# An encoder block on eight cores: mean squares of x from a second copy of x, and a bias laid out in advance

## What was changed

x is loaded a second time with tokens on partitions, 128 tokens at a time, into x_tok and x1 (the own 128 tokens, which the end of the kernel needed in any case, and which came later in the queue before). These four transfers stand in the queue between IN_QA and IN_QK. ScalarE squares each with a sum along the row, which gives the mean squares directly; GpSimd's squares and sums, ScalarE's squares of x_raw, and the eight matmuls go. The bias comes from memory masked and in its final layout as one transfer of 1 MB, in place of eight of 124 KB, the mask (128 KB) and 24 additions on GpSimd; the early weight loads no longer wait for those. On ScalarE the root and the next splits change places.

```diff
-            for n in range(IN_QA, IN_QK + 2):
+            for n in range(IN_QA, IN_QK):
+                load_piece(n)
+            for t in range(TILES):
+                dst = x_tok[:, t - 1, :] if t else x1[:, :]
+                sp.dma_start(dst, x_in[t * P:(t + 1) * P, :]).then_inc(tok_landed[t], 16)
+            for n in range(IN_QK, IN_QK + 2):
                 load_piece(n)
...
-            sp.dma_start(mask[:, :], mask_c).then_inc(bias_landed, 16)
-
-            sp.wait_ge(x_lo_ready, DT)
-            sp.wait_ge(ssq_ready, 1)
-            for h in range(BH):
-                src = bass.AP(bias_tab.tensor, h * BLEN, [[1, OWN_COLS], [BROW, GH], [1, GH * NZ]])
-                sp.dma_start(bias_raw[:, h, :], src).then_inc(bias_landed, 16)
+
+            sp.wait_ge(x_ms_ready, TILES)
+            sp.dma_start(biasm[:, :, :].rearrange("p h k -> p (h k)"), bias_c).then_inc(bias_landed, 16)
             for n in range(OUT, UP[0]):
                 load_piece(n)
-            sp.dma_start(x1[:, :], x_in).then_inc(own_landed, 16)
...
-                if k == 0:
-                    pe.wait_ge(ssq_ready, 1)
-                    for t in range(TILES):
-                        mm = nc.tensor.matmul(ps[STAT_BANK][:, t:t + 1], ssq[:, tok(t)], ones[:, 0:1],
-                                              start=True, stop=True)
-                    mm.then_inc(stat_done, 1)
...
-                if k % 2:
-                    nc.scalar.activation(x_sq[:, k // 2, :], x_raw[:, k, :], ACT.Square).then_inc(x_sq_ready, 1)
-            splits(IN_QA, IN_QK + 3)
-
-
-            act.wait_ge(stat_done, 1)
-            nc.scalar.activation(x_rms[:, :], ps[STAT_BANK][:, 0:TILES], ACT.Sqrt, bias=eps[:, 0:1],
+            splits(IN_QA, IN_QK)
+            for t in range(TILES):
+                act.wait_ge(tok_landed[t], 16)
+                rows = x_tok[:, t - 1, :] if t else x1[:, :]
+                nc.scalar.activation(rows if t else rt[:, 0, :], rows, ACT.Square,
+                                     accum_out=x_ms[:, t:t + 1]).then_inc(x_ms_ready, 1)
+            split(IN_QK)
+            act.wait_ge(x_ms_ready, TILES)
+            nc.scalar.activation(x_rms[:, :], x_ms[:, :], ACT.Sqrt, bias=eps[:, 0:1],
                                  scale=1.0 / D).then_inc(x_rms_ready, 1)
-            split(IN_QK + 3)
+            splits(IN_QK + 1, IN_QK + 4)
...
-            for k in range(DT):
-                if k % 2:
-
-                    pool.wait_ge(x_sq_ready, k // 2 + 1)
-                    sq = x_sq[:, k // 2, :]
-                else:
-                    pool.wait_ge(x_landed[k], 16)
-                    sq = ssq[:, :] if k == 0 else ssq_part[:, :]
-                    step(nc.gpsimd.tensor_tensor(sq, x_raw[:, k, :], x_raw[:, k, :], ALU.mult))
-                if k:
-                    ins = nc.gpsimd.tensor_tensor(ssq[:, :], ssq[:, :], sq, ALU.add)
...
-            pool.wait_ge(bias_landed, 16 * (1 + BH))
-            for h in range(BH):
-                fwd = bias_raw[:, h, ::-1].rearrange("p (k z) -> p z k", z=NZ)
...
```

More of the change, by code:

```diff
@@ L45 @@
 HALVES = D // BANK
-BROW, BLEN, BPAD = 2 * WC - 1, 480, 7
-NZ = 2 * WC - 1
 QA_COLS = AH * HD
@@ L167, in shape_constants, with bias_layout, encoder_program @@
     rope = np.ascontiguousarray(rope.transpose(2, 0, 1, 3)).reshape(P, 2 * TILES * HD)
[L168 to L178, removed]
+    return rope
+def bias_layout(q, table):
+    own, near = q * OWN_COLS + np.arange(OWN_COLS), core_columns(q)[1]
+    row = np.arange(GH)
+    up_down = row[None, :] - row[:, None] + GH - 1
+    out = np.full((OWN_COLS, GH, BH, WIN // GH, GH), MASKED, np.float32)
+    for i, c in enumerate(own):
+        first = min(max(c - WC // 2, 0), GW - WC)
+        for j, kc in enumerate(near):
+            if first <= kc < first + WC:
+                out[i, :, :, j, :] = table[:, up_down, kc - c + WC - 1].transpose(1, 0, 2)
+    return out.reshape(P, BH * WIN)
+def encoder_program(nc, xT_in, x_in, w_in, bias_c, row_gains, final_gain, qk_gains, w_out, w_up, w_down, rope_c,
+                    ident_c, y_out):
     with ExitStack() as ctx:
@@ L204, in encoder_program @@
         space.close()
-        space = ExitStack()
-        bias_raw = sb("bias_raw", [P, BH, GH * NZ], F32, space)
-        space.close()
         u = sb("u", [P, 2, D])
@@ L226, in encoder_program @@
         space.close()
-        space = ExitStack()
-        x_sq = sb("x_sq", [P, DT // 2, SEQ], F32, space)
-        space.close()
         square = sb("square", [P, 4, BANK])
@@ L244, in encoder_program @@
         out_gain = sb("out_gain", [P, D])
-        ssq = sb("ssq", [P, SEQ])
-        ssq_part = sb("ssq_part", [P, SEQ])
+        qkb_rest = sb("qkb_rest", [P, 3 * BH * HD - D])
         vb = sb("vb", [P, 2, V_COLS])
@@ L251, in encoder_program @@
         kbT_lo = sb("kbT_lo", [P, BH // 2, WIN], F32R)
+        space = ExitStack()
+        x_tok = sb("x_tok", [P, TILES - 1, D], F32, space)
+        space.close()
         biasm = sb("biasm", [P, BH, WIN])
@@ L254, in encoder_program @@
         sB = sb("sB", [P, P_SLOTS, WIN])
-        mask = sb("mask", [P, WIN])
         x1 = sb("x1", [P, D])
@@ L262, in encoder_program @@
         table_load = sb("table_load", [P, 2])
+        x_ms = sb("x_ms", [P, TILES])
         x_rms = sb("x_rms", [P, TILES])
@@ L290, in encoder_program @@
         ident_landed = sem("ident_landed")
-        own_landed = sem("own_landed")
+        tok_landed = [sem(f"tok_landed{t}") for t in range(TILES)]
         out_gain_landed = sem("out_gain_landed")
@@ L302, in encoder_program @@
         pool_step = sem("pool_step")
-        x_sq_ready = sem("x_sq_ready")
-        ssq_ready = sem("ssq_ready")
-        stat_done = sem("stat_done")
+        x_ms_ready = sem("x_ms_ready")
         x_rms_ready = sem("x_rms_ready")
@@ L317, in encoder_program @@
         keys_turned = sem("keys_turned")
-        bias_ready = sem("bias_ready")
         prep_turned = sem("prep_turned")
@@ L441, in load_piece @@
                     sp.wait_ge(w_used, OUT)
-                    sp.wait_ge(bias_ready, 1)
                 elif RING.index(n) >= RAW_SLOTS:
@@ L1022, in row_max @@
                 if h == 0:
-                    dve.wait_ge(bias_ready, 1)
+                    dve.wait_ge(bias_landed, 16)
                 if h >= P_SLOTS:
@@ L1079, in _ @@
             nc.vector.reciprocal(y_rstd[:, 0:1], y_rms[:, 0:1]).then_inc(y_rstd_ready, 1)
-            dve.wait_ge(own_landed, 16)
+            dve.wait_ge(tok_landed[0], 16)
             dve.wait_ge(w_used, OUT + 4)
@@ L1187, in _ @@
             nc.gpsimd.memset(ones[:, :], 1.0).then_inc(ones_ready, 1)
-            step(nc.gpsimd.memset(biasm[:, :, NZ * GH:WIN], MASKED))
-            for k in range(DT):
-                if k % 2:
-                    pool.wait_ge(x_sq_ready, k // 2 + 1)
-                    sq = x_sq[:, k // 2, :]
-                else:
-                    pool.wait_ge(x_landed[k], 16)
-                    sq = ssq[:, :] if k == 0 else ssq_part[:, :]
-                    step(nc.gpsimd.tensor_tensor(sq, x_raw[:, k, :], x_raw[:, k, :], ALU.mult))
-                if k:
-                    ins = nc.gpsimd.tensor_tensor(ssq[:, :], ssq[:, :], sq, ALU.add)
[L1203 to L1206, removed]
             pool.wait_ge(tables_landed, 32)
@@ L1303 @@
     w = {n: np.asarray(inputs[n])[0] for n in ("w_in", "w_out", "w_up", "w_down")}
-    bias = np.asarray(inputs["nat_rel_bias"])[0, :, ::-1, ::-1].reshape(BH, -1)
-    bias = np.pad(bias, ((0, 0), (BPAD, BLEN - BPAD - bias.shape[1])))
+    bias = np.asarray(inputs["nat_rel_bias"])[0]
     out_norm = np.concatenate([np.asarray(inputs["out_norm_a_g"])[0], np.asarray(inputs["out_norm_b_g"])[0]])
@@ L1318 @@
     y_out = nc.dram_tensor("y_out", (P, D), F32, kind="ExternalOutput").ap()
-    encoder_program(nc, dram("xT", [m.T for m in mine]), dram("x_own", [m[0:P] for m in mine]), dram("w_in", w["w_in"]),
-                    dram("bias_tab", bias), dram("row_gains", row_gains), dram("final_gain", final_gain),
-                    dram("qk_gains", qk_gains), dram("w_out", w["w_out"]), dram("w_up", w["w_up"]),
-                    dram("w_down", w["w_down"]), dram("rope_c", [c[0] for c in constants]),
-                    dram("mask_c", [c[1] for c in constants]), dram("ident_c", np.eye(P, dtype=np.float32)), y_out)
+    encoder_program(nc, dram("xT", [m.T for m in mine]), dram("x_rows", mine), dram("w_in", w["w_in"]),
+                    dram("bias_c", [bias_layout(core % quarters, bias) for core in range(CORES)]),
+                    dram("row_gains", row_gains), dram("final_gain", final_gain), dram("qk_gains", qk_gains), dram("w_out", w["w_out"]), dram("w_up", w["w_up"]),
+                    dram("w_down", w["w_down"]), dram("rope_c", constants), dram("ident_c", np.eye(P, dtype=np.float32)), y_out)
     r = run_bass_kernel_spmd(nc, per_core, core_ids=list(range(CORES)))
```

## The computation

```python
h = x * rsqrt(mean(x * x, -1) + 1e-6) * norm_attn_g
proj = h @ w_in                                # 1024 -> 512 + 128 + 128 + 3 * 512
qa, ka = rope(rms(qa, q_norm_g)), rope(rms(ka, k_norm_g))
ya = softmax(qa @ ka.T / 8) @ va               # group A, all 512 keys
yb = softmax(qb @ kb.T / 8 + bias[window]) @ vb   # group B, 128 keys of the window
x = x + concat(rms(ya), rms(yb)) @ w_out
x = x + relu(rms(x) @ w_up) ** 2 @ w_down
y = rms(x) * final_norm_g
```

## Where the time went without the edit

| | before |
|---|---|
| time, median of 3 | 222.97 us (222.67 to 223.25) |
| span of the profiled execution, slowest core | 224.4 us |
| busy: PE, DVE, ACT, POOL | 203.1, 164.1, 143.8, 85.6 us |
| moved by DMA | 52.67 MB, mean 235 GB/s |

### One profiled run, no edit

The page is one execution under the profiler, slowest core; times in us unless marked ns, Lnnn a source line. Parts: engine busy times, 40 slices in busy tenths (PEclk is TensorE's granted clock), DMA queues, the critical chain, the costliest instruction groups (busy, mean ns, idle before and its releaser), DMA issues.

```text
span 224.4 us, 2804 instructions; the slowest of 8 cores (213.4 to 224.4 us)
## 1 busy us (share of the span) xinstructions
PE 203.1 (91%) x980; PEld 167.2 (75%) x980; DVE 164.1 (73%) x189; ACT 143.8 (64%) x222; POOL 85.6 (38%) x74
## 2 busy tenths in 40 slices
PE   6876899995999999999899998299999999999990
PEld 6865788884767888888677876288888888888880
DVE  1699956979486775538989999568758977599421
ACT  3786519935618675797599997067677776875012
POOL 2499160599970004082142409920034000632030
PEclk9999999999699999999999999769888888888886
DMA  6999999999999990048898279928999999990002
GB/s 127 272 297 339 220 329 266 294 232 354 357 243 329 343 298 23 0 108 239 240 307 294 77 204 292 292 103 218 309 273 335 293 348 336 348 320 36 0 3 94
DMA packets 18607, 52.67 MB, mean 235 GB/s; under 512 B 2080, under 2 KB 4768, under 8 KB 18592
## 3 DMA queue, kind: packets, MB, share of 16 engines
q1 hardware_dynamic: 18592, 52.48, 76.6%
HBM read 51.95 MB, written 0.52 MB: 234 GB/s over the span
## 4 chain that ended last, share of the span: by engine, by line
PE 61%; ACT 11%; POOL 11%; DVE 10%; issue 3%; DMA 2%; SPq 1%; ACTq 0%; POOLq 0%
PE ps L493 16%; PE ps L494 14%; PE ps L495 14%; ACT w_hi L772 7%; DVE w_lo L966 5%; PE ps L604 5%; POOL u L1276 4%; DVE x_lo L975 4%; PE ps L588 3%; PE ps L533 2%; DMA x_raw<-xT 2%; PE ps L709 2%; POOL rt L1238 1%; POOL rt L1231 1%; PE ps L537 1%
## 5 line engine op out<-in xcount | busy, mean ns | idle before, releaser
L966 DVE TENSOR_TENSOR w_lo<-w_raw,w_hi 128x1024 fp32r<-128x1024 f32 (+1 forms) x82 | 109.3, 1362 | 16.4 <-ACT w_hi L772 15.7
L772 ACT CAST w_hi<-w_raw 128x1024 fp32r<-128x1024 f32 (+1 forms) x90 | 87.9, 995 | 25.1 <-PE ps L495 12.4
L1276 POOL TENSOR_TENSOR u<-u 128x512 f32<-128x512 f32 x8 | 18.7, 2363 | 53.0 <-ACT u L918 53.0
L1266 POOL TENSOR_TENSOR w_lo<-w_raw,w_hi 128x1024 fp32r<-128x1024 f32 x8 | 19.1, 2390 | 36.3 <-ACT w_hi L772 36.3
L493 PE MATMUL ps<-w_hi,uT_hi 128*128 128x512 f32 (+1 forms) x72 | 29.6, 411 | 0.3 <-DVE uT_lo L1122 0.3
L494 PE MATMUL ps<-w_lo,uT_hi 128*128 128x512 f32 (+1 forms) x72 | 29.2, 405 | 0.0
L495 PE MATMUL ps<-w_hi,uT_lo 128*128 128x512 f32 (+1 forms) x72 | 29.0, 403 | 0.0
L493 PE MATMUL ps<-w_hi,x1T_hi 128*128 128x512 f32 x64 | 26.8, 419 | 1.1 <-DVE x1T_lo L1106 0.7
L495 PE MATMUL ps<-w_hi,x1T_lo 128*128 128x512 f32 x64 | 26.3, 411 | 0.0
L494 PE MATMUL ps<-w_lo,x1T_hi 128*128 128x512 f32 x52 | 21.6, 415 | 0.0
L493 PEld LDWEIGHTS ps<-w_hi,uT_hi 128*128 128x128 f32 x72 | 15.8, 220 | 3.2 <-DVE w_lo L966 0.7
(11 more groups left out here) (146 smaller groups left out, 368.8 us busy)
## 6 DMA issues: line engine op xcount, KB each, us to landing
w_raw<-w_down SPq DMA_DIRECT2D x32, 512.0 KB, 7.6
w_raw<-w_up SPq DMA_DIRECT2D x26, 512.0 KB, 7.9
w_raw<-w_in SPq DMA_DIRECT2D x16, 512.0 KB, 15.9
w_raw<-w_out SPq DMA_DIRECT2D x8, 512.0 KB, 13.6
early_raw<-w_up SPq DMA_DIRECT2D x6, 512.0 KB, 9.6
x_raw<-xT SPq DMA_DIRECT2D x8, 256.0 KB, 5.9
w_raw<-w_in SPq DMA_DIRECT2D x8, 128.0 KB, 5.9
bias_raw<-bias_tab SPq DMA_DIRECT2D x8, 124.0 KB, 10.4
```

What stands on the lines that cost most here:

```text
L772: nc.scalar.copy(hi(n), raw(n)).then_inc(hi_split, 1)
L966: nc.vector.tensor_tensor(lo(n), raw(n), hi(n).bitcast(F32), ALU.subtract).then_inc(lo_dve, 1)
L1266: nc.gpsimd.tensor_tensor(lo(n), raw(n), hi(n).bitcast(F32), ALU.subtract).then_inc(lo_pool, 1)
L1276: nc.gpsimd.tensor_tensor(uh, uh, uh, ALU.mult).then_inc(sq_done, 1)
```

## Forecast, written ahead of the run

The prediction took the transfers as the full resource until about 80 us, with pj delayed behind IN_QK+3's split on in-order ScalarE. Its sum was 222.97 + 5.8 - 0.3 = 228.5 us, range 225.3 to 231.5.

## Measured

The edit cost 1.7% of the run time.

| | before | after |
|---|---|---|
| time, median | 222.82 us (4 runs, 222.63 to 223.25) | 227.28 us (4 runs, 226.77 to 228.21) |
| ratio | | 1.017, 95% interval 1.0132 to 1.0208 |
| span of the profiled execution, slowest core | 224.4 us | 225.2 us |
| busy PE, DVE, ACT, POOL | 203.1, 164.1, 143.8, 85.6 us | 197.4, 153.3, 146.8, 62.5 us |

The two spans differ by less than the times, since the profiled execution of before was a disturbed one: on one die TensorE was granted 0.81 of its clock from about 156 us to the end, so nothing behind 150 us of that profile is compared here.

What follows compares the result with a forecast made beforehand.

Steps and rivals of the forecast that it cites:

- The way to the end: From pj through head sums, GpSimd's normalisation and rotation to TensorE's turn and the attention; pj's 5.8 us delay reaches the end.
- its earlier start: TensorE's first product ends some 5 us sooner without GpSimd's squares beside x_lo, but TensorE then waits for the late pieces.
- The terms of the sum: Whole kernel: 5.8 us added for pj's delay behind the four transfers, 0.3 us taken off for GpSimd's bias work.
- all that is removed: GpSimd's squares, statistics matmuls (under 1 us) and bias work gain little; only 0.3 us, for the bias work, is taken off.
- its own price for that case: If IN_QK+3 is not held up beyond 34 us, the sooner start and earlier rstd come through by about 2.5 us.
- The bias: GpSimd's bias work, from 56 to 65 us, is beside a TensorE-bound chain; its removal is allowed 0.3 us.
- The rival that was named: DMA queue carries the new rows without holding up IN_QK+3 beyond 34 us: 220.5 us; faster by over 0.3% had 0.10.

## Looking back

### Why the prediction was right in direction and size, and which terms were not

**The cause of the loss is four transfers of 512 KB put in front of the eight weight pieces IN_QK (queries and keys of group B) in a DMA queue that was already full.** Taken out of the kernel after, with the own 128 tokens back at their late place in the queue and ScalarE's squares reading the other copy of x, they give 218.88 us in place of 227.28; put alone into the kernel before, where nothing reads three of them, they make 228.52 us of 223.24. ScalarE's new squares stay in the first of these, and the bias part put alone into the kernel before made 220.79 us, so neither is the loss.

**The way to the end was as said.** The prediction had the queue moved by 7.2 us and pj (the queries and keys of group A as they leave PSUM), which stands behind the split of IN_QK+3 on in-order ScalarE, at about 40.9 us. Measured, median of the cores: ScalarE's wait for IN_QK+2 ended at 38.14 us in place of 30.80, 7.3 later; pj came at 33.80 us without the four transfers and at 40.37 with them, 6.6 us; against the kernel before it is 5.0 us later (35.37), where 5.8 was said. It moved less than the queue, as in the kernel before it stood behind the root of the mean squares, which waited 2.10 us for the statistics matmuls, and not behind a landing. From pj the delay ran through the head sums and GpSimd's rotation to the turned queries (57.20 to 62.16 us, 5.0 later) and to the second relu (5.4 later); the time rose by 4.5 us. That the order on ScalarE carries it was shown by moving pj, the head sums and the factors ahead of the splits of IN_QK+2 and later, with the transfers left in place: pj at 33.76 us, and 221.25 us in all, below the kernel before (ratio 0.991, 0.989 to 0.993).

**That TensorE would spend its earlier start on waiting was right.** IN_QA are the weights of group A's queries, ahead of IN_QK. With GpSimd's squares gone VectorE's x_lo took 0.75 us each time, and TensorE was through with IN_QA at 26 us in place of 31. Then it waited 6.7 us for the first IN_QK piece, and behind that idle time the granted clock was 0.50 for three microseconds, its lower level of 1.2 GHz, so three matmuls took 1.65 us in place of 0.84. The Trainium skill's page "SBUF — State Buffer" (section "Who interferes with whom") states that a VectorE instruction with two SBUF inputs and a GpSimd instruction that reads SBUF contend for one port pair. The trace agrees: the same x_lo took up to 1.78 us beside GpSimd's squares and 0.75 without.

**The terms of the sum were a little off, both to the same side.** The sum put 5.8 us for the transfers: alone in the kernel before they cost 5.3. It then took off 0.3 us for all that is removed: with the transfers in place the rest of the change gained 1.2 (228.52 to 227.28 us, with ranges that overlap). The 0.5 and the 0.9, less 0.3 by which two measurements of the kernel before differ (222.97 and 223.24), make up the miss of 1.2.

**What the prediction had too small is what the rest gains where nothing delays IN_QK: 4.4 us** (218.88 us without the transfers against 223.24 for the kernel before), where its own price for that case was 2.5. So the transfers cost 8.4 us in the kernel after and 5.3 in the kernel before, and the sum, which adds the terms up, has no place for the 3.1 between. The prediction's reason, that TensorE waits for the late pieces, accounts for little of this: the rest brings pj forward by 1.6 us without the transfers (35.37 to 33.80) and by 1.0 with them (41.42 to 40.37), and the second relu by 1.5 and 1.4. By these profiles, one execution of each kernel, the other 3 us of the 4.4 arise behind the second relu, and no run shows where. Nor is the 8.4 a matter of the slowest core alone: the mean span of the eight cores, over the four runs of each kernel, is 222.8 us with the transfers and 214.4 without. In the two profiled executions that mean is 7.0 us apart, as is the second relu, so part of the difference is that of executions.

**The bias was priced too low.** It had 0.3 us, because TensorE bounds the chain beside it; the bias part alone made 220.79 us, 2.4 less than before. What it is worth beside the transfers wasn't run. The statistics were never taken out alone, so the share of each in the 4.4 us is not known.

**The rival that was named** (the queue carries the new rows without holding up IN_QK+3 beyond 34 us, 220.5 us) fell: ScalarE waited for the piece before that, IN_QK+2, until 37.64 us. The price it put on the change without the delay, a gain of 2.5 us, was on the right side but too small.

**Open:** where the bias part's 2.4 us arise. Up to the second relu the kernel with that part alone does not differ from the kernel before (133.45 and 133.60 us), which speaks for a place behind it. Without GpSimd's additions alone, on another chip, the time was 222.75 us against 222.91 and 223.78 in two measurements of the kernel before, which decides nothing. The early weight loads, which no longer wait for the additions, start at 67.9 to 70.6 us with the bias part and at 68.1 to 70.7 before, so that wait is not it. What one transfer in place of nine is worth wasn't measured by itself.

### What to carry to other kernels

Ask of a new transfer not what it costs but what it is put in front of: here, with the DMA engines 92% busy or more, four transfers of 512 KB moved the wait for the pieces behind them by 7.0 to 7.4 us, some 1.8 us each, and the first instruction of an in-order engine that waits for such a landing holds up all that is written behind it, needed or not. Before giving up the traffic, look whether the instruction that matters can stand ahead of that wait; here eight lines of order on two engines were worth 6.0 us. And price each part of a change with and without the others: here what was left of the change gained 4.4 us without the transfers and 1.2 with them.

The Trainium skill's page "DMA: Bandwidth & Descriptors" (section "Issuing engines are not separate DMA queues") states that transfers started by different engines share the same 16 DMA engines, so by it the token rows would not have been free on another engine's queue. No run here shows it.

### What the runs showed of the hardware

In the second block of the up product GpSimd squares u (L1238, two operations) while VectorE runs eight splits. Both start within 0.05 us of each other, and one of two outcomes follows. The timelines of GpSimd and VectorE in the kernel after, core 0 and then core 4:

```profile
137.62 4.10 POOL L1238 TENSOR_TENSOR u<-u 128x512 f32<-128x512 f32 x2 [7.87 <-ACT u L912]
...
137.64 13.04 DVE L960 TENSOR_TENSOR w_lo<-w_raw,w_hi 128x1024 fp32r<-128x1024 f32 x8
```

```profile
140.04 11.06 POOL L1238 TENSOR_TENSOR u<-u 128x512 f32<-128x512 f32 x2 [7.87 <-ACT u L912]
...
140.04 9.15 DVE L960 TENSOR_TENSOR w_lo<-w_raw,w_hi 128x1024 fp32r<-128x1024 f32 x8
```

On core 0 GpSimd takes 4.10 us, and VectorE's eight splits stretch from 9.15 to 13.04 us. On core 4 GpSimd's squares last 11.06 us and end after VectorE's whole run. TensorE waits for the squares, so the way from the second relu to ScalarE's last scaling of the output takes 80.3 to 82.4 us on the four cores of this profile with the long squares and 75.7 to 78.2 on the other four. That is as large as the change under study. In each of the eight profiles of this study the slowest core has the long squares (9.5 to 11.1 us), that of the kernel before among them. The page "SBUF — State Buffer" of the Trainium skill (section "Who interferes with whom") says that issue order decides who blocks. The recorded starts do not bear that out: GpSimd starts 0.02 us ahead on core 0 and has the short squares, and 0.04 us ahead on core 5 (139.39 against 139.43 us) and has the long ones, 11.09 us. Where page and record differ, the record stands; what decides is open.
